# Transposing attention probabilities by an ordinary matmul with the identity

## What was changed

In `turn`, which all five attentions call, the transpose instruction becomes a matmul that starts and stops its own accumulation. The operands, the destination, the order and the semaphores stay.

```diff
                     for b in range(u.qt + 1):
-                        m = pe.transpose(ps[:, BT + lane, b * P:(b + 1) * P], e[:, b * P:(b + 1) * P], ident)
+                        m = pe.matmul(ps[:, BT + lane, b * P:(b + 1) * P], e[:, b * P:(b + 1) * P], ident,
+                                      start=True, stop=True)
                     m.then_inc(sem["tr"], 2 if diff else 1)
```

## What the kernel has to compute

```python
s = jnp.einsum('bqhd,bkhd->bhqk', qb, k).astype(jnp.float32) * scale
s = s + (cb[..., :, None] - c[..., None, :])
s = jnp.where(qpos[:, None] >= kpos[None, :], s, -jnp.inf)
p = jax.nn.softmax(s, axis=-1).astype(v.dtype)
return jnp.einsum('bhqk,bkhd->bqhd', p, v)
...
p = (p1 - lam * p2).astype(v.dtype)          # differential attention
...
a = jnp.where(mask, jnp.exp(jax.nn.log_sigmoid(z) + after), 0.0)   # stick-breaking
```

## Baseline

| | before |
|---|---|
| time, median of 3 runs | 2194.17 us (2191.85 to 2194.5) |
| profiled execution: time, span | 2194.04 us, 2192.2 us |
| mean granted TensorE clock | 0.938 of full speed |
| TensorE busy | 1942.1 us, 89% of the span, 9020 matmul records |
| VectorE, ScalarE, GpSimd busy | 50%, 38%, 9% |
| transposes (L471) | 360 records, 69.8 us busy, 330 ns mean |
| value products (L490) | 720 records in three shapes, 78.5 us busy |

### One profiled run, no edit

One profiled execution on the slowest core, in us unless ns is written; L12 is line 12 of the kernel. 1 busy time (PEld: TensorE's weight loads), 2 busy tenths in 40 slices (PEclk: granted clock), 3 DMA queues, 4 the chain that ended last, 5 costly groups with the idle time before them and its releaser, 6 DMA issues.

```text
span 2192.2 us, 23655 instructions
## 1 busy us (share of the span) xinstructions
PE 1942.1 (89%) x9020; PEld 1526.5 (70%) x9020; DVE 1092.4 (50%) x1548; ACT 837.7 (38%) x1227; POOL 194.5 (9%) x170
## 2 busy tenths in 40 slices
PE   4984689999998799779899999989868899999997
PEld 2872468888885579447688888766734567888885
DVE  4499433333323444662655542266885336555423
ACT  4444523333213211552555542221185425555321
POOL 0583100000000000700000000000042000000000
PEclk8997899999999899889999999998967999999999
DMA  3411022222222222001132332321200012222321
GB/s 135 135 58 39 1 77 77 96 96 96 96 97 96 85 93 91 20 1 58 58 97 94 100 111 96 106 77 58 96 1 1 1 62 73 96 96 96 107 105 58
DMA packets 25722, 166.28 MB, mean 76 GB/s; under 512 B 3082, under 2 KB 3210, under 8 KB 6704
## 3 DMA queue, kind: packets, MB, share of 16 engines
q1 hardware_dynamic: 23904, 159.88, 21.2%
q0 software_dynamic: 1744, 5.37, 0.8%
HBM read 163.10 MB, written 2.13 MB: 75 GB/s over the span
## 4 chain that ended last, share of the span: by engine, by line
PE 80%; DVE 12%; ACT 4%; POOL 2%; issue 2%; DMA 0%; SPq 0%; POOLq 0%; ACTq 0%; DVEq 0%
PE ps L356 22%; PE ps L358 22%; PE ps L357 22%; DVE cacc L1078 3%; PE ps L389 2%; PE ps L490 2%; DVE w_lo L970 2%; PE ps L471 2%; POOL tmp L318 1%; PE ps L459 1%; DVE tmp L975 1%; ACT ring L740 1%; PE ps L371 1%; PE ps L369 1%; PE ps L370 1%
## 5 line engine op out<-in xcount | busy, mean ns | idle before, releaser
L356 PE MATMUL ps<-a_hi,w_hi 128*128 128x512 f32 x1648 | 656.4, 398 | 71.8 <-DVE a_lo L981 34.0
L357 PE MATMUL ps<-a_lo,w_hi 128*128 128x512 f32 x1648 | 649.2, 394 | 0.0
L358 PE MATMUL ps<-a_hi,w_lo 128*128 128x512 f32 x1648 | 648.9, 394 | 0.0
L356 PEld LDWEIGHTS ps<-a_hi,w_hi 128*128 128x128 f32 x1648 | 314.8, 191 | 148.2 <-issue 58.1
L357 PEld LDWEIGHTS ps<-a_lo,w_hi 128*128 128x128 f32 x1648 | 314.7, 191 | 68.2 <-issue 2.6
L358 PEld LDWEIGHTS ps<-a_hi,w_lo 128*128 128x128 f32 x1648 | 314.1, 191 | 66.8
L669 ACT CAST w_hi<-raw 128x2048 fp32r<-128x2048 f32 x82 | 155.9, 1901 | 448.2 <-PE ps L358 367.5
L970 DVE TENSOR_TENSOR w_lo<-raw,w_hi 128x2048 fp32r<-128x2048 f32 x82 | 187.7, 2290 | 266.6 <-ACT w_hi L669 266.6
L356 PE MATMUL ps<-h_hi,w_hi 128*128 128x512 f32 x528 | 207.9, 394 | 0.0
L358 PE MATMUL ps<-h_hi,w_lo 128*128 128x512 f32 x528 | 205.6, 389 | 0.0
L357 PE MATMUL ps<-h_lo,w_hi 128*128 128x512 f32 x528 | 205.4, 389 | 0.0
(11 more groups left out here) (184 smaller groups left out, 2254.8 us busy)
## 6 DMA issues: line engine op xcount, KB each, us to landing
raw<-weights_dram SPq DMA_DIRECT2D x148, 1024.0 KB, 4.9
xT<-x_in_dram SPq DMA_DIRECT2D x8, 256.0 KB, 7.2
bias_t<-bias_rows_scratch POOLq DMA_DIRECT2D x8, 256.0 KB, 4.2
ncb<-decay_rows_scratch POOLq DMA_DIRECT2D x8, 256.0 KB, 4.7
out_dram<-xT SPq DMA_DIRECT2D x8, 256.0 KB, 2.0
vec<-vectors_dram SPq DMA_DIRECT2D x1, 282.5 KB, 2.9
ring<-ramp_dram POOLq DMA_DIRECT2D x1, 260.0 KB, 4.0
tmp<-positions_dram POOLq DMA_DIRECT2D x1, 256.0 KB, 7.1
```

Of the source, the lines that this page charges most:

```text
L356: pe.matmul(dst, wh, hi[:, k0 + k, :], start=start and k == 0, stop=False)
L357: pe.matmul(dst, wh, lo[:, k0 + k, :], start=False, stop=False)
L358: last = pe.matmul(dst, wl, hi[:, k0 + k, :], start=False, stop=stop and k == nk - 1)
```

## Measured

The kernel now needs 0.83% more time.

| | before | after |
|---|---|---|
| time, median | 2194.34 us (2191.85 to 2195.93, 4 runs) | 2212.06 us (2211.64 to 2213.55, 4 runs) |
| ratio | | 1.0083, 95% interval 1.0066 to 1.0101 |
| profiled execution: time, span | 2194.04, 2192.2 us | 2212.47, 2210.7 us |
| mean granted TensorE clock | 0.938 | 0.946 |
| TensorE records | 9020 | 9380 |

The kernel became 17.7 us slower, while its mean clock rose. The value products stand at L491 now.

The account below looks back on a forecast made before the run. The prediction took the chain of waits to pass through the transposes for every head pair. Their added time on it, +22 us over five attentions, less about 7 taken back, gave net +15, so 2209 us, range 2198 to 2219.

Parts of the forecast that it names:

- the cost of one transpose: All five attentions: each transpose goes from one record to two, about 95 ns more at the upper clock, about twice that at the lower.
- the first attention: First attention: some 38 transposes counted on the chain of waits, 134 ns each before, adding 3.7 us.
- the forget-gate attention, fox: Tail of the forget-gate attention, which GpSimd bounds until then: 18 transposes on the chain, 175 ns each before, adding 2.3 us.
- the differential one, diff: Differential attention: 36 transposes on the chain of waits, 147 ns each before, adding 4 us.
- some 60 in the selected one ... +5.7: Selected attention, TensorE busy nearly all the time: some 60 transposes on the chain, adding 5.7 us.
- 32 ... (+6 at the lower clock): Stick-breaking attention: 32 transposes on the chain of waits, adding 6 us at the lower clock.
- the 7 us taken back: Stick-breaking and differential stages: longer TensorE stretches raise the clock, shortening other products; part fills idle time; about 7 us less.
- The strongest way to the other side: Stick-breaking, differential, projection behind: upper clock throughout, products halve, about 2188 us; faster by over 0.2% was given 6%.

## Review

### Why the prediction was right in its sum, and wrong in some of its terms

The prediction was 2209 us, +15, and the time was 2212 us, +17.7.

**The main cause.** An ordinary matmul of a 128x128 fp32 block with the identity runs as two records where the transpose mode runs one: 720 records instead of 360. In the selected attention 8 blocks took 1.98 us instead of 1.03. TensorE is the limit there (busy 68.5 of 78.4 us before), so the stage grew from 78.4 to 87.3 us, half of the loss. With the change made in that attention alone, the stage again took 87.3 us, and the kernel 2201.0 us against 2194.1. With the transpose mode kept and each transpose issued twice, so that there are 720 records as well, the kernel took 2206.8 us, and its five attentions grew by 14.2 us together, where the change made them grow by 16.9. So most of the loss comes with the number of records alone. In the selected attention the twice-issued transposes cost 8.0 us, and the change 8.9. A single record took 119 ns there in the transpose mode and 124 ns as an ordinary matmul, which is 0.8 us over its 160 records (an estimate) and fits the difference. The other stages differ between these two kernels by -0.9 to +1.9 us, and no run shows why. Outside the attentions they differ by 2.4 us more, of which 1.7 us lie at the start of the projection behind the selected attention.

**Right in kind, short in size: the cost of one transpose.** It was read from the value products of the same attention, which have the same shape, at two records and 223 ns each, so 95 ns more than a transpose. The new transposes took 248 ns in the chain of waits (the work that ended last, followed back), 119 more.

**Near, and in part by luck: the first attention (+3.9 us, 3.7 forecast), the forget-gate attention, fox (+2.7, 2.3 forecast), and the differential one, diff (+3.6, 4 forecast).** The forecast counted only the transposes that lay on the chain of waits before. No run shows that only those count, and the chain itself changed. In the first attention one head pair took 11.3 us before, with 8 transposes on the chain and 6.2 us of ScalarE's work; after, it took 12.3 us, with 18 transposes (36 records) on the chain and 3.1 us of ScalarE's work. The clock also rose in the first attention (0.83 to 0.87) and in fox (0.82 to 0.88), where the forecast expected no rise.

**Wrong in size: "some 60 in the selected one ... +5.7".** It was +8.9, and both factors were short. The price was 119 ns and not 95, and at that price 8.9 us stands for about 75 transposes (an estimate) of the 80 that this attention has. The chain of waits of before had 68 of them on it. In a stage that one engine nearly fills, nearly all of its instructions are on the path.

**Right in mechanism, with its gain too small: the stick-breaking attention, "32 ... (+6 at the lower clock)", and the 7 us taken back.** That stage became 2.2 us shorter. The 7 us were for a clock that rises in this stage and in diff, and for work that fills idle time, without a share for each. In diff the clock hardly moved (0.86 to 0.87), while the stick-breaking stage's went from 0.63 to 0.77. Against the forecast cost of 6 us, this stage alone took back 8.2. In it TensorE waits for the other engines, for up to 4.0 us ahead of its transposes, and in the kernel before the granted clock was at the lower level (half of full speed) for most of it. With twice the transpose records, the clock read 0.83 to 1.00 in windows of 10 us behind the first head pair, where it had read 0.50 to 0.83. At the upper level 16 records took 2.02 us, as 8 had taken 1.94 at the lower, and the value products and scores behind them took 0.81 and 1.11 us, where they had taken 1.48 and 2.06. In the first head pair, still at the lower level, the 16 records took 3.75 us, and that pair became 1.25 us longer; the other three became 3.5 us shorter. With the ordinary matmul in that stage alone, the stage took 90.0 us against 92.3 at a clock of 0.75, and the kernel 2188.7 us against 2194.1. So the gain is the stage's own. Of those 5.4 us, 2.3 are the stage's, 1.4 lie behind the selected attention, and no trace shows the rest.

It is not a property of ordinary matmuls: with the transpose mode kept and each transpose issued twice, the same stage took 89.7 us at 0.77. The forecast laid the rise to longer TensorE stretches; the runs show that it comes with the added transpose records in either mode, and no run separates the length of a stretch from the amount of work. The Trainium skill (TensorE: Matmul & The Clock Gate, Part 4: PE-mode transpose) states that the full clock does not engage for the transpose mode, as it does not count as a busy engine in the same way. By that rule the transposes issued twice should have left this stage's clock where it was; here it rose as far as with ordinary matmuls, so the measurement decides against the rule for fp32 blocks in this kernel.

**The strongest way to the other side did not happen.** It was that the clock rises to the upper level through the whole of the stick-breaking stage and of diff, and into the projection behind, for 2188 us. The two stages had mean clocks of 0.77 and 0.87. Over the first 10 us of the projection behind diff the clock was 0.82 before and 0.79 after: a chain of small steps on the other engines, with TensorE idle for 3.65 us just ahead of it, lies between the last transposes and the projection in both kernels.

The errors partly cancelled: 3.2 us too little in the selected attention against 1.2 us too little taken back in the stick-breaking one (8.2 instead of 7, if all of the 7 is put there). That the sum came within 2.7 us of the time is in part luck.

### What to carry to other kernels

Transpose fp32 blocks in the transpose mode wherever TensorE is the limit: an ordinary matmul with the identity is two records instead of one, about 112 ns more for each 128x128 block at the upper clock, and in a stage that TensorE nearly fills nearly every one of them counts. The Trainium skill (Perfetto Trace Analysis, Transposes) advises the transpose mode over a standard matmul as well; four of the five attentions here agree, by 2.7 to 8.9 us each. In a stage that other engines limit, with the granted clock low, read the clock before pricing TensorE work: there more work on it cost less than nothing, so price such a stage at both levels of the clock, each stage for itself.

### What the runs showed of the hardware that was not expected

- TensorE work that does nothing new made a stage shorter: with each transpose issued twice in the transpose mode, the stick-breaking stage went from 92.3 to 89.7 us, as the granted clock went from 0.63 to 0.77.
- The clock at the start of the projection behind the selected attention differed between kernels whose TensorE work just ahead was the same: 0.66 over its first 5 us before and with the full change, and 1.00 with the change in the selected attention alone, in the stick-breaking one alone, and with the transposes issued twice. It was worth about 1.6 us in the time from there to the projection's first norm sum (23.5 against 21.9 us). Each is one profiled execution, so the cause stays open. A difference of 2 us between two kernels here needs the trace's stage, not the time alone.
